# The sample rows' down-projection on four 32-column strips of TensorE's array

### Which function is being tuned?

```python
def post_block(x, mix, w_out, ln1_w, ln1_b, w_up, w_down, ln2_w, ln2_b):
    x = layer_norm(ALPHA * x + jnp.einsum('btm,md->btd', mix, w_out), ln1_w, ln1_b)
    h = jnp.square(jax.nn.relu(jnp.einsum('btd,df->btf', x, w_up)))
    return layer_norm(ALPHA * x + jnp.einsum('btf,fd->btd', h, w_down), ln2_w, ln2_b)
```

### Which lines change?

A matmul with the 32 sample rows as its weights uses 32 of the array's 128 columns. Before, the 8 hidden chunks `fc` of each 512-column half of the output were summed one after the other in PSUM partitions 64 to 95. After, partition strip `j` (0 to 3) gets half `j // 2` and the chunks of one parity, `j % 2`; four matmuls on four strips follow one another, four rounds of them. Both halves end together, and VectorE adds two partial sums for each, 4 adds in place of 2. The wait for a free bank now covers both banks at the start. The prompt tiles' matmuls are unchanged.

```diff
+            def sample_down(u, n):
+                bi = u // 5 % 2
+                pe.wait_ge(v_yadd, n - 2)
+                for pr in range(4):
+                    for j in range(4):
+                        hf, fc = j // 2, 2 * pr + j % 2
+                        ins = pe.matmul(PB[dn_bank(n + hf)][32 * j:32 * j + 32, :], lhsT=hT[u % 2][:, fc, 384:416],
+                                        rhs=wdn(bi, fc)[:, hf * 512:(hf + 1) * 512], start=(pr == 0), stop=(pr == 3))
+                ins.then_inc(p_dn, 2)
+
             def mlp_down(u):
...
+                    if t == NTP:
+                        sample_down(u, DN0[u] + 2 * ti)
+                        continue
...
-                            lhsT = hT[u % 2][:, fc, 384:416] if t == NTP else hT[u % 2][:, fc, ti * 128:(ti + 1) * 128]
-                            ins = pe.matmul(PB[dn_bank(n)][rows_y(t), :], lhsT=lhsT, rhs=wdn(bi, fc)[:, hf * 512:(hf + 1) * 512],
-                                            start=(fc == 0), stop=(fc == 7))
+                            ins = pe.matmul(PB[dn_bank(n)][:, :], lhsT=hT[u % 2][:, fc, ti * 128:(ti + 1) * 128],
+                                            rhs=wdn(bi, fc)[:, hf * 512:(hf + 1) * 512], start=(fc == 0), stop=(fc == 7))
...
+            def sample_add(u, n):
+                dve.wait_ge(p_dn, n + 2)
+                if u >= 5:
+                    dve.wait_ge(v_yadd, DN0[u - 5] + 2 * 3 + 2)
+                y = [yacc[64:96, NTP, hf * 512:(hf + 1) * 512] for hf in range(2)]
+                for hf in range(2):
+                    part = PB[dn_bank(n + hf)][64 * hf:64 * hf + 32, :]
+                    if u < 5:
+                        dve.scalar_tensor_tensor(y[hf], y[hf], ALPHA, part, op0=ALU.mult, op1=ALU.add).then_inc(v_yev, 1)
+                    else:
+                        TT(y[hf], y[hf], part, op=ALU.add).then_inc(v_yev, 1)
+                for hf in range(2):
+                    dve.wait_ge(v_yev, u // 5 * 2 + hf + 1)
+                    TT(y[hf], y[hf], PB[dn_bank(n + hf)][64 * hf + 32:64 * hf + 64, :], op=ALU.add).then_inc(v_yadd, 1)
```

More of the change, by code:

```diff
@@ L337, in build_nc @@
              "v_gmv", "v_gate", "v_gn", "v_oadd", "v_lst", "v_lmv", "v_lst2", "v_st2", "v_w2", "v_yadd", "v_y"))
+        v_yev = sem("v_yev")
         s_ph2 = sem("s_ph2")
@@ L1086, in ln_stats @@
                 dve.bn_aggr(lmv[0:R, :], lst[0:R, :, :]).then_inc(v_lmv, 1)
+            def sample_add(u, n):
[12 more added lines that the diff above has]
+                    TT(y[hf], y[hf], PB[dn_bank(n + hf)][64 * hf + 32:64 * hf + 64, :], op=ALU.add).then_inc(v_yadd, 1)
             def y_add(u, ti):
                 t = parts(u)[ti]
-                rs, b = rows_y(t), u % 5
+                rs = rows_y(t)
                 if u < 5:
@@ L1094, in y_add @@
                         dve.wait_ge(d_xc, 32)
+                if t == NTP:
+                    sample_add(u, DN0[u] + 2 * ti)
+                    return
                 for hf in range(2):
```

### Where does the old version spend its time?

The page is one execution under the profiler, slowest core; times in us unless marked ns, Lnnn a source line. Parts: engine busy times, 40 slices in busy tenths (PEclk is TensorE's granted clock), DMA queues, the critical chain, the costliest instruction groups (busy, mean ns, idle before and its releaser), DMA issues.

```text
span 891.5 us, 14284 instructions; the slowest of 8 cores (876.1 to 891.5 us)
## 1 busy us (share of the span) xinstructions
PE 750.5 (84%) x4240; PEld 369.3 (41%) x4304; DVE 404.2 (45%) x955; ACT 268.3 (30%) x591; POOL 427.6 (48%) x504
## 2 busy tenths in 40 slices
PE   1354699888899886698889999999999999989873
PEld 0121244444444443253435555454544455444331
DVE  0113478877788887314102212112121121577875
ACT  0111735554555554231331111121211112133131
POOL 6312256766577578561754243432434323256464
PEclk9668899999999999699999999999999999999987
DMA  8999836556776649931388034400245100021121
GB/s 113 163 214 166 170 75 138 111 118 128 151 124 115 143 90 102 128 68 36 48 125 130 19 48 61 66 17 1 26 57 82 27 1 1 1 78 72 47 111 79
DMA packets 145962, 76.82 MB, mean 86 GB/s; under 512 B 107936, under 2 KB 135616, under 8 KB 145888
## 3 DMA queue, kind: packets, MB, share of 16 engines
q1 hardware_dynamic: 116240, 48.41, 26.9%
q0 software_dynamic: 29648, 27.50, 21.8%
HBM read 64.16 MB, written 9.47 MB: 83 GB/s over the span
## 4 chain that ended last, share of the span: by engine, by line
PE 50%; SPq 12%; DMA 11%; DVE 10%; issue 8%; POOL 6%; ACT 3%; DVEq 0%; POOLq 0%; ACTq 0%
PE pb L648 22%; PE pb L630 22%; DMA WA<-w_in 5%; DMA xT<-xb 3%; PE pb L576 3%; PE pb L401 3%; SPq L1567 2%; SPq L1554 2%; SPq L1537 2%; DVE lst L1113 2%; SPq L1540 1%; DVE yacc L1104 1%; DMA swaT<-o_sb 1%; DMA x1T<-x1bf 1%; DVE lst L1083 1%
## 5 line engine op out<-in xcount | busy, mean ns | idle before, releaser
L1433 POOL TENSOR_TENSOR hT<-hr 128x384 bf16<-128x384 bf16 (+2 forms) x160 | 156.8, 986 | 250.6 <-ACT hr L822 249.7
L401 PE MATMUL pb<-WA,xT 128*128 128x512 bf16 (+3 forms) x785 | 184.7, 381 | 57.5 <-DMA xT<-xb 29.8
L630 PE MATMUL pb<-x1T,WA 128*128 128x384 bf16 (+2 forms) x1114 | 206.4, 345 | 15.1 <-ACT hr L822 13.3
L822 ACT ACTIVATE hr<-pb 128x384 bf16<-128x384 f32 (+2 forms) x160 | 82.2, 516 | 336.1 <-PE pb L630 320.3
L1104 DVE TENSOR_TENSOR yacc<-yacc,pb 128x512 f32<-128x512 f32 (+1 forms) x102 | 69.2, 686 | 199.4 <-PE pb L648 199.3
L630 PEld LDWEIGHTS pb<-x1T,WA 128*128 128x128 bf16 x1120 | 109.9, 99 | 109.4 <-issue 25.5
L401 PEld LDWEIGHTS pb<-WA,xT 128*128 128x128 bf16 (+1 forms) x816 | 79.1, 103 | 137.4 <-issue 73.8
L648 PE MATMUL pb<-WB,hT 128*128 128x512 bf16 (+1 forms) x533 | 121.4, 387 | 5.9 <-DVE yacc L1104 3.5
L648 PE MATMUL pb<-WA,hT 128*128 128x512 bf16 (+1 forms) x532 | 117.5, 379 | 0.6
L648 PEld LDWEIGHTS pb<-WB,hT 128*128 128x128 bf16 (+1 forms) x544 | 53.6, 99 | 72.6 <-issue 12.5
L648 PEld LDWEIGHTS pb<-WA,hT 128*128 128x128 bf16 (+1 forms) x544 | 53.0, 98 | 63.9 <-issue 0.8
(11 more groups left out here) (142 smaller groups left out, 741.6 us busy)
## 6 DMA issues: line engine op xcount, KB each, us to landing
yacc<-xp SPq DMA_DIRECT2D x16, 512.0 KB, 4.0
y_p<-yacc SPq DMA_DIRECT2D x16, 512.0 KB, 2.7
WA<-w_up POOLq DMA_DIRECT2D x14, 512.0 KB, 7.6
WA<-w_in POOLq DMA_DIRECT2D x5, 1024.0 KB, 29.7
WA<-w_down POOLq DMA_DIRECT2D x8, 512.0 KB, 6.2
WB<-w_down POOLq DMA_DIRECT2D x8, 512.0 KB, 5.5
yacc<-w_out POOLq DMA_DIRECT2D x1, 2048.0 KB, 49.0
yacc<-w_out POOLq DMA_DIRECT2D x2, 1024.0 KB, 58.2
```

What stands on the lines that cost most here:

```text
L401: ins = pe.matmul(PB[BANK[name]][0:R, 0:c1 - c0], lhsT=xT[s % 2][:, kc, 0:R], rhs=w_in_sb(name)[:, kc, :], start=(kc == 0), stop=(kc == 7))
L630: ins = pe.matmul(PB[up_bank(fc)][:, 0:ncol], lhsT=wup(bi, fc // 2)[:, kc, fc % 2 * 128:fc % 2 * 128 + 128], rhs=x1T[b][:, kc, :], start=( ...
L822: act.activation(hr[n % 2][:, 0:ncol], PB[up_bank(fc)][:, 0:ncol], AF.Relu).then_inc(a_hr, 1)
L1433: TT(hT[u % 2][:, fc, 0:ncol], hr[n % 2][:, 0:ncol], hr[n % 2][:, 0:ncol], op=ALU.mult).then_inc(g_hT, 1)
```

### How fast was the old version?

| | before |
|---|---|
| median time | 892.84 us (887.73 to 938.84, three runs) |
| profiled execution, span | 891.5 us |
| PE busy | 750.5 us (84%) |
| PEld (weight loads) busy | 369.3 us (41%) |
| DVE busy | 404.2 us (45%) |
| ACT busy | 268.3 us (30%) |
| POOL busy | 427.6 us (48%) |
| PE, 560 to 620 us, busy | 59.74 us of 60, granted clock 1.00 |
| PE, 800 to 891 us, busy | 65.90 us of 91, granted clock 0.88 |

### Faster or slower?

Faster: a run takes 0.67% less time than it did.

The kernel with the change takes 887.49 us (median of 9 runs), the kernel before 892.84 us (median of 9 runs). The ratio is 0.9933, 95% interval 0.991 to 0.9956: 6.0 us less, with 3.9 to 8.0 us inside the interval. It leaves out the slow runs, in which the cores of one die show a lower granted clock (three of the nine before, at 938.84 to 989.91 us, and one of the nine after, at 962.95 us), and so it is not the ratio of the two medians, which lie 5.35 us apart. The change is small, but clear of the noise.

What follows compares the result with a forecast made beforehand. TensorE was taken to set the pace where the change acts, VectorE in the last group. Three savings of 2.4 us less 0.9 us in the tail gave 6.3 us, from 892.84 to 886.5 us; range 881 to 893 us.

Steps and rivals of the forecast that it cites:

- TensorE sets the pace for units 0, 5 and 10: Down-projections with sample rows: TensorE bounds them, and the second and third savings of 2.4 us pass straight on.
- The first saving, in unit 0, moves with the DMA behind it: Up-projection after the first sample unit: ScalarE's cast and the transposing DMA move with it, so 2.4 us is kept.
- 2.4 us saved per unit: Sample rows' matmuls in a down-projection: four overlapping passes plus start-up take 1.1 us instead of about 3.5 us.
- The fourth saving is lost and the tail grows by 0.9 us: Last group: VectorE is behind, and four adds of 0.69 us from 776.19 us end near 779.0 us, not 778.02 us.
- up to 797 us: Last group: VectorE, behind at the sample adds from 776.19 us, stays the limit until 797 us.
- The rival, strips that don't overlap: Sample rows' matmuls: exposed weight loads cost three times 1.6 us plus 0.9 us, 898.5 us; no chance of its own given.

### Why was the prediction right, and where it missed?

The forecast was 886.5 us, and the kernel took 887.49 us against 892.84 us. The forecast said 6.3 us less and the ratio of 0.9933 says 6.0 us. The main cause is that the 16 matmuls of the sample rows, 512 columns each on 32 of the array's 128 columns, no longer queue on one strip. With the strips taking turns a unit costs as many slots of 0.216 us as its busiest strip has matmuls, sixteen before and four after. From the start of the down-projection to the next up-projection a unit took 14.01 us with all on one strip, 12.29 us on two strips and 11.43 us on four.

That the forecast lies 0.3 us from the measured saving is partly luck: the interval of the saving is 3.9 to 8.0 us, and the stretches of the traces add up to 6.8 us. Below, the tail is the time from the first matmul of unit 15's down-projection to the end, as the median of the eight cores: 127.46 us before, 128.40 us after.

- **TensorE sets the pace for units 0, 5 and 10: right.** The time from unit 5's down-projection to unit 10's fell by 2.58 us, from 115.18 to 112.60 us, exactly the unit's own saving, and so did the next stretch.
- **The first saving, in unit 0, moves with the DMA behind it: held within the scatter.** From unit 0's down-projection to unit 5's the median fell from 122.6 to 119.0 us. But the waits for the transposed rows in between scatter by 4 us among the cores before and 8 us after, so that one saving is not shown to 0.1 us.
- **2.4 us saved per unit: the term was sized too small.** It allowed 1.1 us for the four rounds, start-up included; they took 0.98 us in the chain, and the saving is 2.58 us. The three together are 7.7 us where 7.2 us were put. The Trainium skill, TensorE: Matmul & The Clock Gate, section "Measured speedup vs the span model", has a figure of 2.38 for three strips. No run here has three; the four of this kernel took the sample rows' part of a unit from 3.55 to 0.98 us, 3.6 times as fast. The prediction says that this figure gives 1.1 us as well, but 2.38 itself makes 1.5 us of 3.5 us, and only an estimate that carries it in proportion from three strips to four gives 1.1 us.
- **The fourth saving is lost and the tail grows by 0.9 us: right in the cause, and in the size partly by luck.** VectorE, not TensorE, is the limit at the sample rows' adds and statistics. The 0.9 us was put for four adds of 0.69 us; they start 0.71 us apart, and the statistics ended 1.02 us later. The tail grew by 0.94 us, but not by carrying this step along, as the next point shows. With unit 15's matmuls and adds put back as before and the rest of the change kept, the tail was 127.24 us, and with only the second pair of adds left out 127.25 us, against 128.40 us. In the first of these two the clock near the end was also higher on seven of eight cores, and the eighth had 127.74 us, so some 0.5 us of that difference goes with the clock.
- **VectorE does not stay the limit without a break, as the prediction had it up to 797 us.** Right behind the sample rows it waits for ScalarE, in the kernel before and in the kernel after, core 4:

```profile
783.95 1.22 DVE L1126 TENSOR_TENSOR yacc<-yacc,lnw_b 128x1024 f32<-128x1024 f32 x1 [4.26 <-ACT yacc L828]
```

```profile
767.98 1.23 DVE L1157 TENSOR_TENSOR yacc<-yacc,lnw_b 128x1024 f32<-128x1024 f32 x1 [3.80 <-ACT yacc L841]
```

The wait is 0.46 us shorter, so of the 1.02 us at the statistics 0.55 us is left where VectorE next starts on unit 15. After that the delay (median of the cores) is 0.7 us at the statistics of unit 16, 0.4 us at the first of unit 17, 0.7 us at the last of unit 18, and 0.94 us at the end. One step left out was what TensorE's earlier start does there. TensorE reaches its wait sooner, idles 4.98 us in unit 17's up-projection instead of 1.85 us, and its clock falls. The windows of the kernel before and then of the kernel after, core 4 (stretch; busy us of PE, PEld, DVE, ACT, POOL with counts; granted clock; DMA share; GB/s), hold the same 32 matmuls of 384 columns:

```profile
784.30:789.80 5.50, 5.50 (x32) 3.15 (x34) 5.29 (x4) 3.79 (x6) 5.50 (x4) 1.00 0.23 95
```

```profile
768.30:775.80 7.50, 7.47 (x32) 3.90 (x34) 6.62 (x5) 3.88 (x6) 6.35 (x5) 0.70 0.23 92
```

With the granted clock at 0.70 of full speed on average, part of it at 1.2 GHz in place of 2.4 GHz, they took 7.47 us instead of 5.50 us. Most of this was hidden behind VectorE. An estimate of unit 16's first statistics without any cost of the clock is 37.7 us of the tail: 36.2 us, as on the cores that kept full clock when the second pair of adds was left out, plus the 1.44 us of these adds. The median was 37.78 us. In the kernel after, unit 16's down-projection started 29.18 us after unit 15's, before 26.59 us: TensorE came later to it although it had finished unit 15 by 2.58 us sooner.
- **The rival, strips that don't overlap (898.5 us): did not come about.** Neither did a weaker form of it that I tested, that only neighbours in the program's order overlap. With the four matmuls of one strip behind each other, strip after strip, a unit took 11.46 us, nearly as with the strips in turns.

Still open is why the 1.02 us at the statistics shrinks to 0.4 us and grows again to 0.94 us at the end: between them VectorE, GpSimd and TensorE wait for each other in turn in units 16 to 19, and leaving out the two adds of 1.4 us took only 1.15 us from the tail. With that, what the adds alone cost at the end is known to some half a microsecond, and not to a tenth.

### What carries over to other kernels?

When matmuls have few weight columns, count them per 32-column strip: a stretch that TensorE bounds costs the count on the busiest strip, and splitting even two halves of the output over two strips halves it at no cost in adds. Let the strips take turns in the program: with eight matmuls on one strip and then eight on the other, the stretch took twelve slots in place of eight. Splitting the sum itself over strips costs an add for each part, which is free only where the adding engine has idle time. So read each instance of the change by the wait that ends last in its own stage, and where the other engine is behind, keep the split that adds no work. For this kernel that would be four strips in units 0, 5 and 10 and two strips in unit 15; an estimate from the stretches is three times 2.58 us and 0.77 us in the tail, 8.5 us less than before. It was not run.

### What did the runs show of the hardware?

- Sixteen matmuls standing strip by strip, four on each, ran in four rounds, with starts 13 ns apart in a round. TensorE thus took matmuls on free strips ahead of earlier ones on a busy strip. The Trainium skill, TensorE: Matmul & The Clock Gate, section "The mechanism", calls matmuls a strict queue without reordering; the time of this run (11.46 us, where that rule gives some 13.4 us) disagrees, and the measurement decides. The records don't name the strip, so this is read from the times and the program's order.
- In longer runs on one strip the overlap is partial: with eight matmuls on one strip ahead of eight on another, the second strip began with the fifth of the first, and the unit took twelve slots, 13.17 us.
- The clock followed the idle time inside unit 17's up-projection. Behind 1.85 us (before) and 2.11 us (two strips, one after the other) it stayed at 1.00 on all eight cores, behind 3.55 us (the second adds left out) it fell to half, 1.2 GHz in place of 2.4 GHz, on five of eight, and behind 4.98 us (changed) and 2.69 us (two strips, taking turns) on all eight. The last shows that the length alone doesn't decide.
